# Layer 1's bulk transfers issued by GpSimd instead of SyncE in a two-layer decoder kernel

### Which function is being tuned?

```python
def odd_mixer(y, cos, sin, w_in, b_in, sinks, w_out, b_out):
    proj = y @ w_in + b_in
    q, k, v, z = jnp.split(
        proj, [ATTN_WIDTH, ATTN_WIDTH + KV_WIDTH, ATTN_WIDTH + 2 * KV_WIDTH], axis=-1)
    ...
    q = partial_rotary(q.reshape(b, s, N_HEADS, HEAD_DIM), cos, sin)
    k = partial_rotary(k.reshape(b, s, N_KV_HEADS, HEAD_DIM), cos, sin)
    ...
    attn = sliding_window_gqa_sinks(q, k, v, sinks)      # window 128, blocks of 128 queries
    return (attn * jax.nn.silu(z)) @ w_out + b_out

# in reference(), for layer 1:
y = rms_norm(h, norm_g[layer])
h = h + odd_mixer(y, cos, sin, ...)
return rms_norm(h, final_norm_g)
```

### What was edited?

Three kinds of transfer move to GpSimd: the y loads of tiles 1 to 7 (one 1 MB transfer for each tile instead of four of 256 KB), the residual rows of blocks 5 to 31, and the stores of blocks 0 to 30. The last store, the first five residual loads and the y loads of tile 0 and the halo stay on SyncE. A store's place in the order goes from a lag of 12.5 to 9.6 us, right behind the final product.

```diff
 AFTER = {
     "op": [("DVE", "rs", 0.1), ("ACT", "fs", 1.2), ("POOL", "fr", 3.2), ("ACT", "fn", 8.0), ("POOL", "ff", 9.5),
-           ("SP", "st", 12.5), ("SP", "hl", 20.5)],
+           ("POOL", "st", 9.6), ("POOL", "hl", 20.5)],
...
             if i % 4 == 2:
-                orders["SP"].append((now, no, ("yl", i // 4 + 2, 0)))
+                orders["POOL"].append((now, no, ("yl", i // 4 + 2, 0)))
...
+        if (what, i) == ("k", 0):
+            orders["POOL"].append((now + 0.9, no, ("yl", 1, 0)))
         for eng, name, lag in AFTER[what]:
+            if i == NB1 - 1 and name == "st":
+                eng = "SP"
...
# SyncE
-        def load_yL(i):
-            for st in range(4):
-                b = 4 * i + st
-                e.wait_ge(*sig["ys%d" % ((1 + b) % 2)].of(1 + b))
-                e.dma_start(out=yL[:, i % 2, st, :, :].rearrange("p k t -> p (k t)"), in_=y1_d[1 + b]).then_inc(
-                    *sig["yl%d" % (4 * (i % 2) + st)].inc(b))
...
-            if what == "yl" and i < NT1:
-                e.wait_ge(*mm.of(("zl", i - 2, 7)))
-                load_yL(i)
             if what == "hl":
                 if i < 0:
                     layer0_done(e)
                     for n in range(5):
                         load_h(n)
-                elif i + 5 < NB1:
-                    load_h(i + 5)
...
             if what == "st":
-                e.wait_ge(*sig["finV" if i == NB1 - 1 else "fin"].of(i))
+                e.wait_ge(*sig["finV"].of(i))
                 e.dma_start(out=out_d[128 * i:128 * i + 128, :], in_=h1[:, i % 5, :]).then_inc(
                     *sig["hs%d" % (i % 5)].inc(("out", i)))
...
# GpSimd
+        def load_yL(i):
+            for st in (2, 3):
+                e.wait_ge(*sig["ys%d" % ((1 + st) % 2)].of(4 * i + 1 + st))
+            e.dma_start(out=yL[:, i % 2, :, :, :].rearrange("p s k t -> p s (k t)"),
+                        in_=y1_d[4 * i + 1:4 * i + 5].rearrange("s p n -> p s n")).then_inc(*sig["pyl%d" % (i % 2)].inc(i))
...
+            if what == "yl" and i < NT1:
+                e.wait_ge(*(mm.of(("zl", i - 2, 7)) if i >= 2 else mm.of(("vl", -1))))
+                load_yL(i)
+            if what == "hl" and i + 5 < NB1:
+                n = i + 5
+                e.wait_ge(*sig["po%d" % (i % 2)].of(i))
+                e.wait_ge(*sig["hb%d" % ((n + 1) % 8)].of(n + 1))
+                e.dma_start(out=h1[:, n % 5, :], in_=h1_d[128 * n:128 * n + 128, :]).then_inc(
+                    *sig["px%d" % (n % 5)].inc(n))
+            if what == "st":
+                e.wait_ge(*sig["fin"].of(i))
+                e.dma_start(out=out_d[128 * i:128 * i + 128, :], in_=h1[:, i % 5, :]).then_inc(
+                    *sig["po%d" % (i % 2)].inc(i))
```

More of the change, by code:

```diff
@@ L102 @@
     + ["wl%d" % i for i in range(15)] + ["hs%d" % i for i in range(8)] + ["ys%d" % i for i in range(2)]
-    + ["yl%d" % i for i in range(8)] + ["nt%d" % i for i in range(2)] + ["tq%d" % i for i in range(2)] + ["tk%d" % i for i in range(2)]
+    + ["pyl%d" % i for i in range(2)] + ["px%d" % i for i in range(5)] + ["po%d" % i for i in range(2)]
+    + ["yl%d" % i for i in range(5)] + ["nt%d" % i for i in range(2)] + ["tq%d" % i for i in range(2)] + ["tk%d" % i for i in range(2)]
     + ["qd%d" % i for i in range(8)] + ["qr%d" % i for i in range(3)]
@@ L548, in _ @@
                         *sig["yl%d" % st].inc(st))
-        def load_yL(i):
-            for st in range(4):
-                b = 4 * i + st
-                e.wait_ge(*sig["ys%d" % ((1 + b) % 2)].of(1 + b))
-                e.dma_start(out=yL[:, i % 2, st, :, :].rearrange("p k t -> p (k t)"), in_=y1_d[1 + b]).then_inc(
-                    *sig["yl%d" % (4 * (i % 2) + st)].inc(b))
         def load_h(n):
-            if n >= 5:
-                e.wait_ge(*sig["hs%d" % (n % 5)].of(("out", n - 5)))
             e.wait_ge(*sig["hb%d" % ((n + 1) % 8)].of(n + 1))
@@ L584, in _ @@
                         *sig["xk%d" % x].inc(i))
-                if i == 0:
-                    e.wait_ge(*mm.of(("vl", -1)))
-                    load_yL(1)
             if what == "qd":
@@ L615, in _ @@
             if what == "st":
-                e.wait_ge(*sig["finV" if i == NB1 - 1 else "fin"].of(i))
+                e.wait_ge(*sig["finV"].of(i))
                 e.dma_start(out=out_d[128 * i:128 * i + 128, :], in_=h1[:, i % 5, :]).then_inc(
                     *sig["hs%d" % (i % 5)].inc(("out", i)))
-        for n in range(27, 32):
-            e.wait_ge(*sig["hs%d" % (n % 5)].of(("out", n)))
+        for n in range(29, 32):
+            e.wait_ge(*(sig["hs1"].of(("out", n)) if n == 31 else sig["po%d" % (n % 2)].of(n)))
     @block.tensor
@@ L754, in _ @@
                 arrived.add(i)
-                for st in range(4):
-                    e.wait_ge(*sig["yl%d" % (4 * (i % 2) + st)].of(4 * i + st))
+                if i:
+                    e.wait_ge(*sig["pyl%d" % (i % 2)].of(i))
+                for st in range(0 if i else 4):
+                    e.wait_ge(*sig["yl%d" % st].of(st))
             if what == "k":
@@ L1211, in _ @@
                 if j == 0:
-                    e.wait_ge(*sig["x%d" % (i % 5)].of(("1", i)))
+                    e.wait_ge(*(sig["x%d" % i].of(("1", i)) if i < 5 else sig["px%d" % (i % 5)].of(i)))
                 hv = h1[:, i % 5, 512 * j:512 * j + 512]
```

### What did one profiled run look like?

How to read it: one execution, slowest core, us unless ns; L and a number is a source line. 1 busy time by engine, 2 the same in 40 slices (tenths; PEclk the granted TensorE clock), 3 DMA queues, 4 the chain that set the end, 5 groups by cost and what they waited for, 6 DMA issues and landing times.

```text
span 1531.4 us, 29743 instructions; the slowest of 8 cores (1510.6 to 1531.4 us)
## 1 busy us (share of the span) xinstructions
PE 1434.8 (94%) x8400; PEld 719.1 (47%) x8400; DVE 858.7 (56%) x1605; ACT 703.1 (46%) x1398; POOL 499.1 (33%) x879
## 2 busy tenths in 40 slices
PE   3999999999999999999999999879888999999984
PEld 2444444444444444645556444434444555554442
DVE  3445554554654653645545446335656777776775
ACT  4244343342442442433434332246665677677762
POOL 2321231231231331322323232132535445445334
PEclk9999999999999999999999999889998999999997
DMA  8995332431431331533332283267897667675542
GB/s 164 173 187 94 105 68 49 127 60 49 131 56 49 118 56 47 132 58 110 53 100 63 57 154 77 111 192 139 169 183 167 170 176 177 179 176 150 145 111 83
DMA packets 161575, 178.62 MB, mean 117 GB/s; under 512 B 115480, under 2 KB 125432, under 8 KB 157704
## 3 DMA queue, kind: packets, MB, share of 16 engines
q1 hardware_dynamic: 152776, 134.90, 34.0%
q0 software_dynamic: 8208, 41.42, 17.2%
q10 hardware_dynamic: 432, 0.41, 0.1%
HBM read 122.27 MB, written 67.78 MB: 124 GB/s over the span
## 4 chain that ended last, share of the span: by engine, by line
PE 79%; DVE 6%; issue 5%; ACT 4%; DMA 3%; POOL 2%; SPq 1%; DVEq 0%; ACTq 0%; POOLq 0%
PE ps L646 40%; PE ps L726 14%; PE ps L742 12%; PE ps L823 5%; PE ps L790 3%; PE ps L653 1%; ACT P L830 1%; ACT L830 1%; DMA XP<-Kc 1%; PE ps L807 1%; PE ps L809 1%; DVE SW L1068 1%; DMA PF<-P 1%; DVE ps L1166 1%; DVE SZ L973 1%
## 5 line engine op out<-in xcount | busy, mean ns | idle before, releaser
L646 PE MATMUL ps<-yT,we 128*128 128x512 bf16 (+1 forms) x3456 | 692.0, 362 | 0.0
L646 PEld LDWEIGHTS ps<-yT,we 128*128 128x128 bf16 x3456 | 337.6, 98 | 344.5 <-issue 4.3
L742 PE MATMUL ps<-yL,w 128*128 128x512 bf16 (+1 forms) x1096 | 254.3, 384 | 1.9 <-DVE y1s L970 1.5
L726 PE MATMUL ps<-wo,big 128*128 128x512 bf16 x1056 | 230.4, 379 | 5.0 <-DVE big L970 3.5
L830 ACT ACTIVATE P<-ps,nm 128x128 bf16<-128x128 f32 x512 | 144.8, 371 | 74.8 <-DVE nm L973 74.4
L970 DVE TENSOR_TENSOR h<-ps,h 128x512 f32<-128x512 f32 x130 | 89.3, 687 | 149.2 <-PE ps L726 136.5
L726 PEld LDWEIGHTS ps<-wo,big 128*128 128x128 bf16 x1056 | 102.9, 98 | 128.4 <-issue 7.6
L1311 POOL TENSOR_TENSOR big<-SW,SZ 128x512 bf16<-128x512 f32 (+1 forms) x72 | 94.8, 1317 | 208.5 <-DVE SW L970 208.5
L742 PEld LDWEIGHTS ps<-yL,w 128*128 128x128 bf16 x1096 | 104.8, 99 | 120.9 <-issue 11.6
L1068 DVE TENSOR_TENSOR_SCAN SW<-SU,wcar 128x512 f32<-128x512 f32 (+1 forms) x72 | 86.4, 1200 | 115.2 <-POOL SU L1294 94.4
L973 DVE SCALAR_TENSOR_TENSOR SZ<-SU,cstt,SZ 128x512 f32<-128x512 f32 (+1 forms) x144 | 101.8, 707 | 77.9 <-ACT SZ L830 66.1
(11 more groups left out here) (108 smaller groups left out, 1469.8 us busy)
## 6 DMA issues: line engine op xcount, KB each, us to landing
h<-x_ext SPq DMA_DIRECT2D x33, 512.0 KB, 5.1
h1d<-h SPq DMA_DIRECT2D x32, 512.0 KB, 2.9
h1d<-rowc POOLq DMA_DIRECT2D x32, 512.0 KB, 8.1
h<-h1d SPq DMA_DIRECT2D x32, 512.0 KB, 4.5
out<-h SPq DMA_DIRECT2D x32, 512.0 KB, 3.3
y1d<-y1s SPq DMA_DIRECT2D x33, 256.0 KB, 2.2
yL<-y1d SPq DMA_DIRECT2D x33, 256.0 KB, 5.0
we<-wB POOLq DMA_DIRECT2D x8, 1024.0 KB, 16.5
```

The lines of the kernel that those rows point to most:

```text
L646: r = e.matmul(out=ps[:, b, 0:n], lhsT=wk[:, kc, :], rhs=src(kc), start=kc == 0, stop=kc == 7)
L726: r = e.matmul(out=ps[:, bk, :], lhsT=big[:, kc, 128 * st:128 * st + 128], rhs=wo[:, kc, 512 * nh:512 * nh + 512], start=o == 0, stop=o == 15)
L742: r = e.matmul(out=ps[:, b, 0:n], lhsT=wk[:, kc, :], rhs=src(kc), start=kc == 0, stop=kc == 7)
```

### How long did it take before?

| | |
|---|---|
| median of 3 runs | 1535.08 us |
| the profiled execution's own time | 1533.16 us |
| its span on the slowest core (core 2) | 1531.4 us |
| spans of the 8 cores | 1510.6 to 1531.4 us |
| busy: TensorE / VectorE / ScalarE / GpSimd | 94% / 56% / 46% / 33% |
| TensorE's waits between 1060 and 1240 us | for ScalarE's zg 6.9 us, for the qT transfer 4.4 us, for ScalarE's P 3.7 us |
| GpSimd's issue of the load of fgr | 0.66 us |
| SyncE's queue q1, whole span | 134.90 MB, 34.0% of 16 engines |
| GpSimd's queue q0, whole span | 41.42 MB, 17.2% of 16 engines |

### Did it help?

New time over old: 1.0147, so slower.

The changed kernel is slower. Against the kernel before its ratio is 1.0147, 95% interval 1.0095 to 1.0198, about 22.6 us on 1535.5 (the median of four runs). Its two runs took 1557.46 and 1558.47 us against 1530.79 to 1539.87 before. (Runs in which the cores of one die ended clearly later than those of the other at a lower clock, which occur with every kernel here, are left out of all times and ratios.) The profiled execution of the changed kernel took 1558.47 us; its spans are 1535.4 to 1556.6 us by core, core 3 the slowest. All eight cores are longer than in the profile before (1510.6 to 1531.4 us). Layer 0 is unchanged: up to 980 us TensorE is busy 942.6 to 944.4 us on every core in both profiles.

The account below looks back on a forecast made before the run. TensorE was taken to set layer 1's pace, idle 15.0 us between 1060 and 1240 us. Half of that plus 3 us of clock, about 10 us, less 1 to 2 us, gave 8 to 9 us: 1526 us, range 1512 to 1540.

Parts of the forecast that it names:

- the small transfers should then land nearer their shortest time: SyncE's queue, layer 1: with bulk moved off, small transfers like XP (12.82 us) and PF (10.31 us) should land sooner.
- the two terms of gain: TensorE, layer 1: half of 15.0 us idle time won, plus 3 us from the clock, about 10 us together.
- the 7.5 us of idle time to be won: TensorE, 1060 to 1240 us: half of its 15.0 us idle, short waits at tile boundaries, counted as won.
- the 3 us of clock: TensorE, layer 1: the granted clock falls after pauses, so fewer pauses should give 3 us.
- The zg wait: TensorE at tile boundaries, middle of layer 1: 6.9 us, taken as ScalarE's, so no gain beyond the estimate was counted.
- SyncE's standing: SyncE no longer stands waiting for GpSimd's final product (54.2 us) or a store's landing (13.6 us).
- The cost on GpSimd: 65 issues, estimated at 43 us, off the path except where PU or frs comes late: 1 to 2 us back.
- The strongest way to the other side: GpSimd's issues and store-landing waits delay PU and frs; TensorE waits 0.4 us more in 32 blocks, clock falls: 1548 us.

### Why was the prediction wrong?

It said 1526 us, faster with a chance of 0.54, and a range of 1512 to 1540 us; the kernel takes 1558 us, 1.0147 times the time before. Names used below: frs is a one-column scale of the final norm that GpSimd computes; PU is its masked copy of a transposed block of P (the softmax weights); zg is the gate that ScalarE makes and that TensorE's v projection waits for; qT is a 1 MB transfer of q for the next tile.

**The main cause.** The bulk that GpSimd now issues, the stores above all, is in flight on a second queue beside SyncE's small transposes of P, while before both stood in one queue in a fixed order. The longest of these transposes between 1060 and 1240 us took 9.2 to 13.1 us by core before and 12.8 to 21.2 us after. GpSimd works in order and needs the transposed block, so it stood up to 14.9 us at once, and 80.2 instead of 62.1 us in all of layer 1; behind it stood frs, then ScalarE's final norm and gate zg, and TensorE's waits for zg rose from 7.1 to 20.8 us on average over the cores, all its waits between 1060 and 1420 us from 17.6 to 30.2 us. The stores moved alone in the kernel before cost a ratio of 1.0083, and with the stores alone put back the changed kernel stood at 1.0059 instead of 1.0147, its zg waits at 7.2 us.

That the zg waits come through frs is shown: with frs ahead of that wait in GpSimd's order and no transfer moved, they were 2.2 us, and the changed kernel took 1539.3 and 1544.0 us. That all of the loss comes this way is not: the same reordering makes the kernel before faster too (0.9951), and with it in both kernels the change still costs 14.0 of its 22.6 us, now as waits for PU, which needs the transposes, and for the transfer qT. So the place of frs accounts for some 9 of the 22.6 us (an estimate, as one of the times is the mean of two runs); for the rest the frs order is no remedy, and TensorE waits more directly for late transfers.

**The step that failed** is "the small transfers should then land nearer their shortest time". The prediction took SyncE's single queue, in which bulk and small transfers are mixed, for the cause of the late landings, as if bulk on another queue cost a small transfer nothing; both queues are served by the same 16 engines, busy for 0.85 to 0.88 of the time between 1060 and 1180 us before the change. The longest copies for the k swap (XP) there did land sooner, 5.6 to 11.4 instead of 8.0 to 13.2 us by core; the longest transposes landed later, 12.8 to 21.2 instead of 9.2 to 13.1 us. From this step came the two terms of gain. Of the 7.5 us of idle time to be won, the waits for qT and P did shrink (5.0 us on core 4), but zg and PU took back 18.6. Of the 3 us of clock, a term for which the prediction gave no row, nothing came, as the longer pauses went with a lower clock (0.94 to 0.86 between 1100 and 1160 us on core 4).

**The zg wait was misread.** The prediction set it aside as ScalarE's own. In the kernel before, frs moved ahead of one wait of GpSimd took the zg waits from 7.1 to 0.0 us and the time to a ratio of 0.9951: behind ScalarE stood GpSimd all along. The row that said so was in the trace of core 4 before, between 1085 and 1115 us:

```profile
ACT h L830 <- POOL frs L1383: 7.6, 2, 6.2
```

**What SyncE's standing was worth.** The prediction counted SyncE's waits for GpSimd's final product (54.2 us) and for the landing of stores (13.6 us) as a burden. They went, and SyncE's wait for P grew from 77.6 to 158.6 us on core 4. That standing may even have done good by holding the stores back; with the stores back on SyncE more than half of the loss was gone, but no run separates the standing from the queue.

**The cost on GpSimd** was rightly sized in time and too low in price. 65 issues were estimated at 43 us; GpSimd's busy time, in which the profile does count its own issues, rose from 499.1 to 540.5 us with 65 instructions more. The price was set at 1 to 2 us; with copies of 0.61 us in place of the issues and all transfers left alone the kernel before took 1538.5 us, a ratio of 1.0025, so 3.8 us. The strongest way to the other side, which the prediction gave with 1548 us, was this one, GpSimd's issues and its wait for a store's landing delaying PU and frs. Its direction and its order of waits were right; that the moved transfers hold up the transposes themselves, which is larger, was missing from it.

**What stays open.** How the remaining loss divides between residual loads and y loads wasn't run; with the stores back on SyncE it is 1.0059, with an interval from 1.0016 to 1.0103. Nor was a store on GpSimd at its old place (lag 12.5 us), so the second queue and the earlier place aren't told apart; stores placed later still (17.7 us) left 1.0098. Nor is it settled why two cores of a die get a clock of 0.81 for some 160 us. Their longest single waits (6.3 and 7.7 us on core 3) are shorter than the 10.8 us of core 4, whose clock came back to 0.94 in the next 60 us. The stage isn't the change's own: the kernel before with frs first has it on core 3 (0.80 and 0.81 between 1120 and 1240 us).

### What carries over to other kernels?

Before bulk transfers are moved to a second issuing engine, ask what the first queue's order was keeping apart: list the small transfers that an in-order engine waits for, and look whether the bulk will now be in flight with them. Then follow that engine's order one step further, for the small item behind the wait (here a one-column frs) can matter more than the one that waits: moving it ahead was the one edit here that made the kernel faster. An idle issuing queue is no gain by itself.

### What did the runs show of the hardware?

A transpose of 128x1024 bf16 from SBUF to SBUF landed in 3.0 to 3.1 us at its shortest and in 21.2 us at its longest; the one of 16.8 us had a store, a bias addition and SyncE's own loads in flight beside it. A 512 KB store issued by GpSimd took 0.60 us of its time, and before most of them it stood some 0.6 us for its own product (15.0 us in 24 waits on core 3); a y load of 1 MB took 0.79 to 1.21 us to issue. Besides full speed TensorE held a steady clock of 0.81 for 160 us on two cores of a die while the other two cores of that die did not, and a 128x512 matmul that took 379 ns took 437 ns there. The Trainium skill's page "DMA: Bandwidth & Descriptors", section "SWDGE vs HWDGE vs iDMA", advises plain and transposing transfers for SyncE and ScalarE, and GpSimd for accumulating or irregular ones; by that rule none of the moved transfers, all plain ones, belonged on GpSimd, and the measured ratio of 1.0147 agrees with it, though no run here compares ScalarE as the issuer.
